# Per-stage reordering in a transformer forward pass: halves of the first modulation, sink column, order of attention work

## The chip, the cores and the metric

The kernel runs on one core of one Trainium2 chip. The metric is the device time of one execution in microseconds (us), the median of several runs. All times below are in us unless ns is written.

## The reference

The input x is 256 tokens of 1024 features, fp32. Two blocks follow one another. Every layer takes a shift, a scale and a gate from a projection of a condition vector c ("ada"): `mod = silu(c) @ ada_w + ada_b`, and then `h = rms_norm(x) * (1 + scale) + shift`, `x = x + gate * f(h)`.

```
stage 0 moba: q,k,v,p,gates = split(h @ w_in); per-head rms norm of q,k; 8 heads; softmax(q k^T + bias) v;
              pooling branch; sigmoid gates; @ w_out
stage 1 conv: causal depthwise conv (3 taps) on h @ w_up; silu(u_g) * u_v; @ w_down
stage 2 ffn : silu(g) * u; @ w2            stage 4, 5, 7: the same with other weights
stage 3 swa : 16 query heads, 4 key heads, window 128, a learned sink logit per head in the softmax's sum
stage 6 fox : 16 heads, causal softmax with a forget gate F_q - F_k added to the logits
```

## The kernel before

**Precision and units.** Each matrix product is made of three fp32r products, hi x hi, hi x lo and lo x hi. Weights come in 215 units of 128 x 2048 fp32 (1 MB), through a ring of five slots (`raw`, `hi`, `lo`). SyncE's queue loads a unit once the unit five before it is used (`unit_done`). ScalarE writes its hi part (L536, inside `split_to`), VectorE the lo part (L972), TensorE waits for lo in `take`. A unit of an attention's input projection holds four tiles of 128 features for 512 columns, so a block of 512 columns takes two units (first and second half of the features) and, for each of two row tiles t of 128 tokens, 8 x 3 matmuls of 512 columns (`block_rows`, L1611 to L1613; one "row" below is one k, three matmuls).

**The order.** Every engine runs one hand-written instruction list. The order within an engine is the order of the program, and semaphores tie the engines. So where a wait stands in a list, all that is behind it on that engine waits too.

**The start.** SyncE loads ident, c, then the first 2048 columns of ada_w in eight pieces of 128 rows (1 MB each, `pro[i]`), x after the third piece, then units 0, 1, 2 and so on. VectorE adds the pieces, weighted by silu(c), into `pro_sum` (`pro_piece`, L1215 and L1218). TensorE transposes `pro_sum` (L1800), VectorE reduces it to columns, adds ada_b and makes `acol` (1 + scale, times the norm's gain). ScalarE forms `hf` = x^T * acol + shift from the transposed normalised x (`modulated`, L576), VectorE splits it into `h_hi` and `h_lo` (`split_h`, L1007, L1009). Then TensorE multiplies: block 0 for t = 0, 1, `turn_block(0)`, block 1 for t = 0 and, with one `turn_block` after each, on to block 2.

**Norms of q and k.** A product of a block and row tile ("e") goes through ScalarE's `block_square`, VectorE's `block_sums`, ScalarE's `block_root` (Sqrt; the exp of the heads needs another activation table, so the two alternate with table loads) or `block_roots` (two at once), VectorE's `block_norm`, TensorE's `turn_block` (transposes to bank S, L1625) and ScalarE's `block_evict` (L689). `logits` of head 8 (`SWITCH`) wait until all are evicted.

**Attention heads.** Step t of each engine's list serves several heads: TensorE `logits(t+1)`, `turn(t-2)` (transposes P, L1666), `values(t-3)` (L1684, L1686); VectorE `max_of(t)` (L1114, L1115, masked logits to P and their maximum), `normalise(t-1)`, for odd t-3 `out_lo` (L1133); ScalarE for odd t-3 `out_hi` (L729), `exps(t)` (L708, L709), `pt_copy(t-2)` (L723). In swa ScalarE makes one more exp for the sink (L712) and VectorE adds it (L1123). TensorE's `logits(h)` wait for the maximum of head h-2, `turn(h)` for the normalised P and the copy of head h-1, `exps` for the maximum. Behind the heads of a step come the row products still to be made (`step_rows`, ROWS_STEP), a `turn_block`, in swa at steps 3 to 8 three idle matmuls (`busy`, L1718), and at steps 10, 13, 14 and 17 a part of the output product (`step_out`, L1446 to L1448). Splits of units stand at fixed steps in ScalarE's and VectorE's lists.

**Ada pieces.** The later modulations are summed inside the stages. GpSimd issues the loads of pieces, and VectorE sums a piece (L930, two sums) at the units of PIECES_AT, TensorE transposes at SUMS_AT, VectorE reduces to columns at COLS_AT (L953 to L961).

## Time and profile before

| | us |
|---|---|
| median of 3 runs | 1488.42 (1484.76 to 1490.22) |
| the profiled execution | 1485.89 |
| its span, first to last instruction | 1484.1 |
| TensorE busy | 1405.3 (95%) |
| VectorE busy | 1085.7 (73%) |
| ScalarE busy | 730.7 (49%) |
| GpSimd busy | 140.7 (9%) |
| mean granted clock of TensorE | 0.983 of 2.4 GHz |

The moba stage reaches to about 206, conv to 413, ffn to 610, swa to 724, two ffn to 1117, fox to 1286, the last ffn to the end. Busy shares are of the span. A wait is the idle time of an engine just before an instruction, with what released it. The granted clock (PEclk) is given as a share of 2.4 GHz: 0.50 is 1.2 GHz. In the profile PE is TensorE, DVE VectorE, ACT ScalarE, POOL GpSimd, SP SyncE.

### The profile page before, as it was taken

What the parts mean: (1) busy time and instruction counts of PE and PEld (TensorE: products, weight loads), DVE (VectorE), ACT (ScalarE), POOL (GpSimd) and SP (SyncE); (2) the same over time, 40 slices, a digit from 0 to 9 for tenths busy, and PEclk for the clock granted to TensorE, in tenths of its full rate; (3) what the DMA queues carried; (4) which work ended last, traced back from release to release, by engine and by line L of the source; (5) the groups of instructions that cost most, each with busy time, mean ns of one, the idle gap of its engine ahead of it and who ended that gap; (6) DMA issues with size and microseconds to landing.
All of it is one profiled execution on the core that took longest, in us unless ns stands there. A gap on an engine that the chain in (4) does not pass through costs nothing.

```text
span 1484.1 us, 18511 instructions
## 1 busy us (share of the span) xinstructions
PE 1405.3 (95%) x7259; PEld 1162.7 (78%) x7259; DVE 1085.7 (73%) x1523; ACT 730.7 (49%) x1033; POOL 140.7 (9%) x199
## 2 busy tenths in 40 slices
PE   2899999999999999998999999999999989999998
PEld 1688988999878888765788887788878755788886
DVE  5878977898979997766578887788886435566444
ACT  3653464444554433776643336443447555553332
POOL 1111001111012220000011110111110000000000
PEclk9899999999999999999999999999999997999999
DMA  9876757788679997350598886788845430475552
GB/s 352 280 223 233 241 170 255 248 279 261 234 253 351 335 345 274 114 170 1 163 311 301 300 300 213 252 303 300 293 156 178 167 113 1 142 255 182 183 183 76
DMA packets 189289, 333.63 MB, mean 225 GB/s; under 512 B 8850, under 2 KB 132478, under 8 KB 188180
## 3 DMA queue, kind: packets, MB, share of 16 engines
q1 hardware_dynamic: 161392, 236.02, 47.0%
q0 software_dynamic: 27232, 96.21, 19.3%
q8 instruction: 58, 0.95, 0.3%
q10 hardware_dynamic: 580, 0.23, 0.1%
q14 instruction: 27, 0.22, 0.0%
HBM read 331.27 MB, written 1.15 MB: 224 GB/s over the span
## 4 chain that ended last, share of the span: by engine, by line
PE 82%; DVE 9%; ACT 5%; issue 2%; DMA 2%; SPq 0%; ACTq 0%; DVEq 0%
PE bank L1483 10%; PE bank L1485 10%; PE bank L1484 10%; PE bank L1446 8%; PE bank L1448 8%; PE bank L1447 7%; PE bank L1378 4%; PE bank L1379 4%; PE bank L1380 4%; DVE lo L972 4%; PE bank L1611 2%; PE bank L1613 2%; PE bank L1612 2%; PE bank L1684 2%; DMA V<-in_ada_w 1%
## 5 line engine op out<-in xcount | busy, mean ns | idle before, releaser
L972 DVE TENSOR_TENSOR lo<-raw,hi 128x2048 fp32r<-128x2048 f32 x215 | 491.0, 2287 | 77.0 <-ACT hi L536 76.4
L536 ACT ACTIVATE hi<-raw 128x2048 fp32r<-128x2048 f32 x215 | 405.6, 1910 | 19.3 <-DMA raw<-in_w_out 12.8
L1483 PE MATMUL bank<-hi,h_hi 128*128 128x512 f32 x704 | 278.1, 395 | 3.6 <-DVE lo L972 2.0
L1485 PE MATMUL bank<-hi,h_lo 128*128 128x512 f32 x704 | 274.5, 390 | 0.0
L1484 PE MATMUL bank<-lo,h_hi 128*128 128x512 f32 x704 | 274.2, 389 | 0.0
L1446 PE MATMUL bank<-hi,o_hi 128*128 128x512 f32 x504 | 204.3, 405 | 11.6 <-DVE lo L972 9.5
L1448 PE MATMUL bank<-hi,o_lo 128*128 128x512 f32 x504 | 197.4, 392 | 0.0
L1447 PE MATMUL bank<-lo,o_hi 128*128 128x512 f32 x504 | 196.9, 391 | 0.0
L648 ACT ACTIVATE KT<-bank 128x256 f32<-128x256 f32 x88 | 33.8, 384 | 312.9 <-PE bank L1485 312.8
L1483 PEld LDWEIGHTS bank<-hi,h_hi 128*128 128x128 f32 x704 | 132.2, 188 | 33.8 <-DVE lo L972 3.9
L1485 PEld LDWEIGHTS bank<-hi,h_lo 128*128 128x128 f32 x704 | 132.1, 188 | 28.1
L1484 PEld LDWEIGHTS bank<-lo,h_hi 128*128 128x128 f32 x704 | 132.3, 188 | 26.2
L1378 PE MATMUL bank<-h_hi,hi 128*128 128x256 f32 x480 | 138.4, 288 | 3.3 <-DVE lo L972 3.3
L1379 PE MATMUL bank<-h_lo,hi 128*128 128x256 f32 x480 | 136.5, 284 | 0.0
L1380 PE MATMUL bank<-h_hi,lo 128*128 128x256 f32 x480 | 136.4, 284 | 0.0
L930 DVE SCALAR_TENSOR_TENSOR ada_sum<-ada,c_act,ada_sum 128x512 f32<-128x512 f32 x156 | 117.1, 751 | 9.3 <-DMA ada<-in_ada_w 2.8
L1446 PEld LDWEIGHTS bank<-hi,o_hi 128*128 128x128 f32 x504 | 95.0, 188 | 34.1 <-DVE lo L972 12.8
L930 DVE SCALAR_TENSOR_TENSOR ada_sum<-V,c_act,ada_sum 128x512 f32<-128x512 f32 x152 | 113.9, 750 | 4.3 <-DVE ada_sum L930 0.5
L492 POOL DMA_DIRECT2D V<-in_ada_w x76 | 54.2, 713 | 637.4 <-DVE ada_sum L930 369.9
L492 POOL DMA_DIRECT2D ada<-in_ada_w x100 | 71.4, 714 | 444.7 <-DVE ada_sum L930 408.8
L1448 PEld LDWEIGHTS bank<-hi,o_lo 128*128 128x128 f32 x504 | 94.8, 188 | 20.9
L1447 PEld LDWEIGHTS bank<-lo,o_hi 128*128 128x128 f32 x504 | 95.2, 189 | 17.5
(215 smaller groups left out, 2001.5 us busy)
## 6 DMA issues: line engine op xcount, KB each, us to landing
raw<-in_ffn_w SPq DMA_DIRECT2D x176, 512.0 KB, 5.3
ada<-in_ada_w POOLq DMA_DIRECT2D x100, 512.0 KB, 6.0
raw<-in_ffn_w SPq DMA_DIRECT2D x44, 1024.0 KB, 6.5
V<-in_ada_w POOLq DMA_DIRECT2D x76, 512.0 KB, 5.9
raw<-in_w_up SPq DMA_DIRECT2D x22, 1024.0 KB, 5.2
raw<-in_w_in SPq DMA_DIRECT2D x16, 1024.0 KB, 7.7
raw<-in_fox_w_in SPq DMA_DIRECT2D x12, 1024.0 KB, 5.2
raw<-in_w_down SPq DMA_DIRECT2D x11, 1024.0 KB, 6.5
```

The costliest lines, as they stand in the source:

```text
L536: nc.scalar.activation(hi[:, n % NS, :], raw[:, n % NS, :], ACT.Copy).then_inc(hi_ready, 1)
L930: nc.vector.scalar_tensor_tensor(acc, in0=src, scalar=c_act[:, col:col + 1], in1=acc, op0=ALU.mult, op1=ALU.add).then_inc(ada_step, 1)
L972: nc.vector.tensor_tensor(lo[:, n % NS, :], raw[:, n % NS, :], hi[:, n % NS, :].bitcast(F32), ALU.subtract).then_inc(lo_ready, 1)
L1378: mm(outp, wh, xh, start=start, stop=False, skip_group_check=True)
L1379: mm(outp, wh, xl, start=False, stop=False, skip_group_check=True)
L1380: return mm(outp, wl, xh, start=False, stop=stop, skip_group_check=True)
L1446: mm(outp, xk_hi, wh[:, k, cut], start=start, stop=False, skip_group_check=True)
L1447: mm(outp, xk_hi, wl[:, k, cut], start=False, stop=False, skip_group_check=True)
L1448: ins = mm(outp, xk_lo, wh[:, k, cut], start=False, stop=stop, skip_group_check=True)
L1483: mm(bank[:, :], xk_hi, wh[:, i, :], start=k == 0, stop=False, skip_group_check=True)
L1484: mm(bank[:, :], xk_hi, wl[:, i, :], start=False, stop=False, skip_group_check=True)
L1485: ins = mm(bank[:, :], xk_lo, wh[:, i, :], start=False, stop=k == KD - 1, skip_group_check=True)
```

## The change

- **Start.** The first shift and scale are made by halves of the features. Each piece is 128 rows by 2 x 512 columns (0.5 MB) and lies in V, QT, TB or ada (none in raw any more, so units 0 to 4 wait for nothing). SyncE loads eight first halves (x after three), unit 0, three second halves, unit 1, five second halves, unit 2 on. The first four units are block 0 half 0, block 1 half 0, block 0 half 1, block 1 half 1. ScalarE's `opened(i)` and VectorE's `split_opened(i)` make h in the order (t 0, half 0), (t 1, half 0), (t 0, half 1), (t 1, half 1). The rows' and biases' transposes stand ahead of `turn_x` on TensorE, and ScalarE's copy to `cols` ahead of `normed`. VectorE's second-half sums stand between the splits.
- **Sink.** P has two more columns, 128 and 385, P being 386 wide with the second part from column 129 (`SECOND`). In swa GpSimd writes -sink there (`sinks`), after the earlier head in that buffer is transposed. The exps cover it, so their accumulated sums hold it. L712 and L1123 are gone. GpSimd's piece loads of stage 4 on come behind `sinks(3)`.
- **Order in swa and fox.** `step_rows` comes after the logits and ahead of `turn`; in fox `turn_block` stands between them too. The fox rows are spread over steps 0 to 8, the last (block 5, t 1) into bank S. Fox norms take roots two at a time, and splits of both stages stand at other steps.
- **Conv.** Pieces are summed at units 5 to 26 (5 and 16 have two) instead of 3 to 28.

The diff's core (left out: the tile definitions, `split_opened`, `pro_piece` and `pro_columns`, which do by half what their forerunners did, and the new column ranges in `max_of` and `normalise`):

```diff
-ROWS_STEP = {"swa": (3, 3, 2), "fox": (8,) * 6}
+ROWS_STEP = {"swa": (3, 3, 2), "fox": (7, 7, 6, 6, 8, 6, 0, 4, 4)}
...
-        from0, over = (2, 26) if n0 > 10 else (3, 27)
+        from0, over = (5, 22) if kind0 == "conv" else (2, 26) if n0 > 10 else (3, 27)
...
-            return (G[0], G[1], M)[(2 * (b - 2) + t) % 3] if KINDS[s] == "fox" else G[t]
+            if KINDS[s] == "fox":
+                return S if (b, t) == (5, 1) else (G[0], G[1], M)[(2 * (b - 2) + t) % 3]
+            return G[t]
...
-            for i in range(KD):
+            for i in range(2 * KD):
...
-                sp.dma_start(pro[i], a["ada_w"][0][P * i:P * (i + 1), 0:2 * D]).then_inc(pro_full[i], 16)
+                if i in (KD, KD + 3):
+                    m = (i - KD) // 3
+                    load(m, *unit_source(0, m))
+                r, half = i % KD, i // KD
+                if half:
+                    sp.wait_ge(pro_step, r + 1)
+                columns = a["ada_w"][0][P * r:P * (r + 1), 0:2 * D].rearrange("p (a b) -> p a b", a=2)
+                sp.dma_start(pro[r].rearrange("p (a b) -> p a b", a=2),
+                             columns[:, :, 512 * half:512 * (half + 1)]).then_inc(pro_full[r], 16)
...
-                    for m in range(NUNITS[kind]):
+                    for m in range(0 if s else 2, NUNITS[kind]):
...
+            def sinks(s):
+                pool.wait_ge(nsink_done, 1)
+                pool.wait_ge(xt_done, 4 * s + 4)
+                for h in range(HEADS[KINDS[s]]):
+                    n = HEAD0[s] + h
+                    if n >= 3:
+                        pool.wait_ge(tr_done, n - 2)
+                    nc.gpsimd.tensor_copy(P_of[n % 3][:, P:P + 2 + T:T + 1],
+                                          nsink[:, h:h + 1].to_broadcast([P, 2])).then_inc(sink_set, 1)
...
+            load_pieces(4)
+            sinks(3)
...
+            def opened(i):
+                t, h = opening(i)
+                act.wait_ge(acol_ready, h + 1)
+                act.wait_ge(xt_done, 2 * t + h + 1)
+                if i >= 2:
+                    act.wait_ge(h_ready, i - 1)
+                src = A[0] if i == 3 else A[2 * t + h]
+                for n in range(4):
+                    k = 4 * h + n
+                    ins = nc.scalar.activation(hf[:, 4 * (i % 2) + n, :], src[:, P * n:P * (n + 1)], ACT.Identity,
+                                               bias=modc[:, 0, k:k + 1], scale=acol[:, 0, k:k + 1])
+                ins.then_inc(hf_ready, 1)
...
-                nc.scalar.activation(pr[:, 0:P], pr[:, 0:P], ACT.Exp, bias=st[:, 2:3], scale=-1.0, accum_out=st[:, 4:5])
-                ins = nc.scalar.activation(pr[:, P:384], pr[:, P:384], ACT.Exp, bias=st[:, 3:4], scale=-1.0,
-                                           accum_out=st[:, 5:6])
+                first, second = FIRST, SECOND
...
-                    ins = nc.scalar.activation(st[:, 6:8], st[:, 2:4], ACT.Exp, bias=sink[:, h:h + 1])
-                ins.then_inc(exp_done, 1)
+                    act.wait_ge(sink_set, h + 1)
+                    first, second = slice(0, P + 1), slice(P + 1, P + 2 + T)
+                nc.scalar.activation(pr[:, first], pr[:, first], ACT.Exp, bias=st[:, 2:3], scale=-1.0, accum_out=st[:, 4:5])
+                nc.scalar.activation(pr[:, second], pr[:, second], ACT.Exp, bias=st[:, 3:4], scale=-1.0,
+                                     accum_out=st[:, 5:6]).then_inc(exp_done, 1)
...
-            modulated(0, 0)
+            opened(0)
+            opened(1)
...
-            modulated(0, 1)
+            opened(2)
+            split_to(2)
+            opened(3)
...
-                        if t in (1, 3, 5, 7):
-                            split_through(s, 7 + (t - 1) // 2)
-                        elif t == 17:
-                            split_through(s, 11)
+                        if t in (7, 10, 12, 14, 17):
+                            split_through(s, 7 + (7, 10, 12, 14, 17).index(t))
...
+                        if 1 <= t < 5:
+                            block_square(s, t + 3)
...
-                        if 2 <= t < 6:
-                            block_root(s, t + 2)
-                        if 1 <= t < 5:
-                            block_square(s, t + 3)
-                        if t in (5, 6):
-                            block_values(s, t - 3)
+                        if t in (2, 4):
+                            block_roots(s, t + 2)
+                        if t in (5, 8):
+                            block_values(s, 2 + t // 8)
...
-                        elif t in (3, 5, 7, 8, 9, 11):
-                            split_through(s, 11 + (3, 5, 7, 8, 9, 11).index(t))
+                        elif t in (3, 7, 8, 10, 12, 14):
+                            split_through(s, 11 + (3, 7, 8, 10, 12, 14).index(t))
...
+            def pro_columns(h):
...
+            pro_columns(0)
+            pro_piece(KD)
...
-            split_h(0, 0)
+            split_opened(0)
+            split_opened(1)
+            for i in range(KD + 1, KD + 4):
+                pro_piece(i)
...
-            split_h(0, 1)
+            for i in range(KD + 4, 2 * KD):
+                pro_piece(i)
+            pro_columns(1)
+            split_opened(2)
+            split_to(2)
+            split_opened(3)
...
-                        if t in (1, 2, 4, 6, 8):
-                            split_through(s, 6 + t // 2)
+                        if t in (5, 8, 11, 13, 15):
+                            split_through(s, 6 + (5, 8, 11, 13, 15).index(t))
...
-                        if 2 <= t < 6:
-                            block_sums(s, t + 2)
+                        if 1 <= t < 5:
+                            block_sums(s, t + 3)
+                        if t < 4:
+                            split_through(s, 8 + t)
+                        elif t in (8, 9, 11, 13, 14):
+                            split_through(s, 12 + (8, 9, 11, 13, 14).index(t))
+                        if t in (2, 4):
...
-                        if t in (0, 1, 3, 4, 6, 8, 9, 10, 12):
-                            split_through(s, 8 + (0, 1, 3, 4, 6, 8, 9, 10, 12).index(t))
+                            block_norm(s, t + 3)
...
-                    w = W0[s] + 2 * b + k // 4
+                    w = unit_of_block(s, b, k // 4)
...
-                        pe.wait_ge(h_ready, 4 * s + 2 * t + k // 4 + 1)
+                        pe.wait_ge(h_ready, 4 * s + 2 * t + k // 4 + 1 if s else 2 * (k // 4) + t + 1)
...
+                        elif r == 7:
+                            pe.wait_ge(bk_ready, N0[s] + len(NORMED[kind]))
...
-                        if r != 2 and before in VALUES[kind]:
+                        if r not in (2, 7) and before in VALUES[kind]:
...
-                if h in (SWITCH, SWITCH + 1) and KINDS[s] == "fox":
-                    pe.wait_ge(v_ready, V0[s] + 3 + h - SWITCH)
+                if h == SWITCH and KINDS[s] == "fox":
+                    pe.wait_ge(v_ready, V0[s] + 3)
...
+                if h == SWITCH and KINDS[s] == "fox":
+                    pe.wait_ge(v_ready, V0[s] + 4)
...
-                    ins = nc.tensor.transpose(turn_bank(h)[:, P * c:P * (c + 1)], P_of[n % 3][:, P * c:P * (c + 1)], ident[:, :])
+                    first = P * c + int(c > 0)
+                    ins = nc.tensor.transpose(turn_bank(h)[:, P * c:P * (c + 1)], P_of[n % 3][:, first:first + P], ident[:, :])
...
-            def attention_step(s, t):
+            def attention_step(s, t, block=None):
...
+                if KINDS[s] != "moba":
+                    step_rows(s, t)
+                if block is not None:
+                    turn_block(s, block)
...
-                    attention_step(s, t)
-                    if t in turns:
-                        turn_block(s, 4 + turns.index(t))
-                    step_rows(s, t)
+                    block = 4 + turns.index(t) if t in turns else None
+                    attention_step(s, t, block if kind == "fox" else None)
+                    if kind == "swa" and t in turns:
+                        turn_block(s, block)
...
-            pe.wait_ge(c_done, 1)
-            for h in range(2):
+            turn_x(0, 0)
+            turn_half(0, 1, 0, A[2])
+            def pro_turn(h):
+                pe.wait_ge(pro_step, KD * (h + 1))
...
-                    if part == 0:
-                        pe.wait_ge(pro_step, KD)
...
-                        first = D * part + 512 * h + P * i
+                        first = D * h + 512 * part + P * i
...
+            pro_turn(0)
...
-                    block_rows(s, 0, 0, 0, KD)
-                    block_rows(s, 0, 1, 0, KD)
+                    block_rows(s, 0, 0, 0, 4)
+                    pe.wait_ge(hf_ready, 1)
+                    turn_half(0, 1, 1, A[0])
+                    block_rows(s, 0, 1, 0, 4)
+                    block_rows(s, 1, 0, 0, 4)
+                    block_rows(s, 1, 1, 0, 4)
+                    pro_turn(1)
+                    block_rows(s, 0, 0, 4, KD)
+                    block_rows(s, 0, 1, 4, KD)
+                    block_rows(s, 1, 0, 4, KD)
...
-                    block_rows(s, 1, 0, 0, KD)
+                    block_rows(s, 1, 1, 4, KD)
...
-                    block_rows(s, 1, 1, 0, KD)
+                    block_rows(s, 2, 0, 0, 4)
...
-                    block_rows(s, 2, 0, 0, KD)
+                    block_rows(s, 2, 0, 4, KD)
...
```

## Rows read from the trace of the kernel before

**Rows 1.** The page: busy time, granted clock in 40 slices, costliest groups.
```profile
PE 1405.3 (95%) x7259; PEld 1162.7 (78%) x7259; DVE 1085.7 (73%) x1523; ACT 730.7 (49%) x1033; POOL 140.7 (9%) x199
...
PEclk9899999999999999999999999999999997999999
...
L972 DVE TENSOR_TENSOR lo<-raw,hi 128x2048 fp32r<-128x2048 f32 x215 | 491.0, 2287 | 77.0 <-ACT hi L536 76.4
```
**Rows 2.** TensorE's waits: line, released by, us in total, times, longest.
```profile
PE bank L1666 <- ACT work L723: 7.7, 7, 3.4
PE bank L1611 <- DVE lo L972: 5.2, 1, 5.2
...
PE bank L1655 <- DVE stat L1115: 3.2, 1, 3.2
```
**Rows 3.** Windows at the start: length, busy of each engine, clock, DMA.
```profile
37.90:42.60 4.70, 0.00 (x0) 0.00 (x0) 4.53 (x7) 3.77 (x7) 1.97 (x3) 0.50 1.05 389
42.60:45.20 2.60, 2.52 (x6) 2.09 (x7) 2.57 (x3) 2.23 (x7) 0.42 (x1) 0.50 0.98 346
45.20:54.90 9.70, 9.70 (x43) 7.89 (x42) 9.21 (x12) 5.64 (x8) 0.71 (x1) 0.98 0.62 199
```
**Rows 4.** Timeline of the start: start, us, engine, line, idle before.
```profile
21.72 2.35 DVE L1218 SCALAR_TENSOR_TENSOR pro_sum<-raw,c_act,pro_sum 128x2048 f32<-128x2048 f32 x1 [3.44 <-DMA raw<-in_ada_w]
...
31.91 2.35 DVE L1218 SCALAR_TENSOR_TENSOR pro_sum<-ada,c_act,pro_sum 128x2048 f32<-128x2048 f32 x1 [0.22 <-DMA ada<-in_ada_w]
...
36.86 1.51 ACT L576 ACTIVATE tn<-bank,modc,acol 128x128 f32<-128x128 f32 x4 [0.22 <-DVE acol L1241]
...
79.50 0.50 PE L1650 MATMUL bank<-KT,QT 64*128 64x128 f32 x4
```
**Rows 5.** Timeline of the conv stage, TensorE's waits and VectorE ahead.
```profile
253.76 0.35 PE L1378 MATMUL bank<-h_hi,hi 128*128 128x256 f32 x1 [1.02 <-DVE lo L972]
...
381.95 1.54 DVE L930 SCALAR_TENSOR_TENSOR ada_sum<-V,c_act,ada_sum 128x512 f32<-128x512 f32 x2
...
395.11 0.69 DVE L953 TENSOR_REDUCE modc<-bank 128x4 f32<-128x512 f32 x1
...
402.00 0.50 PE L1446 MATMUL bank<-hi,o_hi 128*128 128x512 f32 x1 [2.03 <-DVE lo L972]
```
**Rows 6.** Windows of conv's and swa's low clock; timeline of ScalarE in swa.
```profile
217.60:219.80 2.20, 0.00 (x1) 0.00 (x1) 1.20 (x3) 2.20 (x7) 0.00 (x0) 0.97 0.00 0
219.80:223.00 3.20, 3.20 (x15) 3.20 (x16) 2.33 (x3) 2.44 (x3) 0.00 (x0) 0.50 0.00 0
665.70:669.40 3.70, 3.66 (x14) 2.35 (x14) 3.63 (x14) 1.49 (x7) 0.00 (x0) 0.65 0.00 0
...
649.59 0.28 ACT L712 ACTIVATE stat<-stat,sink 128x2 f32<-128x2 f32 x1
...
660.57 1.90 ACT L536 ACTIVATE hi<-raw 128x2048 fp32r<-128x2048 f32 x1
```
**Rows 7.** GpSimd's groups by line: busy us, mean ns, idle before.
```profile
L499 POOL MEMSET f_rows<- 68x4096 f32 x1 | 3.5, 3550 | 0.0
...
L1925 POOL MEMSET const-float32-0.0<- 128x1 f32 x1 | 0.1, 98 | 0.2 <-issue 0.2
```
**Rows 8.** Fox: windows at 1.2 GHz, TensorE's step pitch, ScalarE's table load.
```profile
1204.80:1209.60 4.80, 4.75 (x11) 3.78 (x12) 1.76 (x8) 0.99 (x4) 0.00 (x0) 0.51 0.00 0
1225.60:1245.10 19.50, 19.48 (x52) 10.72 (x52) 8.99 (x26) 10.15 (x20) 0.00 (x0) 0.53 0.00 1
...
1222.29 1.28 ACT L708 ACT_TABLE_LOAD   x1
1223.59 0.40 ACT L708 ACTIVATE work<-work,stat 128x128 f32<-128x128 f32 x1
...
1249.00 0.49 PE L1655 MATMUL bank<-KT,QT 64*128 64x128 f32 x2
...
1251.88 0.48 PE L1655 MATMUL bank<-KT,QT 64*128 64x128 f32 x2
```

More of the change, by code:

```diff
@@ L188, in build @@
         A, G, M, S = banks[0:4], banks[4:6], banks[6], banks[7]
[L190 to L191 removed]
+        P_of = [work[:, 386 * n:386 * n + 386] for n in range(3)]
+        PT_of = [work[:, 1158 + 384 * n:1542 + 384 * n] for n in range(2)]
+        FIRST, SECOND = slice(0, P), slice(P + 1, P + 1 + T)
         hid_hi = o_hi[:, 0:6, :].rearrange("p (a b) t -> p a b t", a=3)
@@ L293, in conv_bank, with unit_of_block, opening @@
             return G[half] if j else A[2 + half]
+        def unit_of_block(s, b, half):
+            return W0[s] + (2 * half + b if KINDS[s] == "moba" and b < 2 else 2 * b + half)
+        def opening(i):
+            return i % 2, i // 2
         def product_bank(s, b, t):
@@ L363, in unit_source @@
                 if m < 6:
-                    c = BLOCKS[kind][m // 2]
-                    return w_in[:, 4 * (m % 2):4 * (m % 2) + 4, 512 * c:512 * (c + 1)], 4
+                    b, half = (m % 2, m // 2) if m < 4 else (2, m % 2)
+                    c = BLOCKS[kind][b]
+                    return w_in[:, 4 * half:4 * half + 4, 512 * c:512 * (c + 1)], 4
                 if m < 16:
```

91 lines of the change are left out of this document (47 added, 44 removed).

## The prediction

> **What bounds it now.** I read the page's busy table and clock line first [rows 1]: TensorE is busy for 95% of the span, so the time is its work plus its waits plus what runs at 1.2 instead of 2.4 GHz. Next the waits of TensorE [rows 2]: beside the start they sit in few places, on VectorE's split of a unit (L972), on ScalarE's copy L723 and on VectorE's max. Last the engine windows around each wait, for the granted clock. Everywhere else TensorE has no gap, so an edit is worth what it does to four places: the start, the end of the conv stage, the swa attention, the fox attention. The program executed in 1485.89 around a span of 1484.1; the median of the runs shown is 1488.42, 2.5 more.
>
> **1. The start.** Before, TensorE idles from 37.9 to 42.6, does 6 matmuls in 2.6 at 1.2 GHz, then one per 0.226 at 2.4 GHz (43 in 9.7) [rows 3]. The 48 matmuls that the change brings forward (first halves of blocks 0 and 1, both row tiles) equal in number the first 48 of before, done at 54.9 (the next instruction comes 0.5 later, on a wait); logits start at 79.50 [rows 4]. After the change:
> - First-half pieces are 0.5 MB. On the same queue before, the fourth piece of 1 MB was there at 21.72 (with x before it 5 MB) and the eighth at 31.91 (9 MB) [rows 4]. Eight halves and x are 5 MB, so they land at 21.7; both weight units and the second halves, 11 MB in all, at about 37 to 38 by the 2.55 per MB between those rows.
> - A sum over 1024 columns is half of 2.35 [rows 4], 1.2. From the end of the last sum (34.3) to ScalarE's first use of acol (36.86) before is 2.6 [rows 4]; so acol of half 0 comes at 22.9 + 2.6 = 25.5.
> - VectorE then has in line piece 8 (1.2), the lo of unit 0 (2.29 [rows 1]), and the cast and split of a quarter of h (512 columns each, estimated at a quarter of 2.29 apiece: 1.1): 25.5 + 1.2 + 2.3 + 1.1 = 30.1, and TensorE starts near 30.6 instead of 42.7. Three pieces and the lo of unit 1 end at 37.6, four more pieces at 42.4. TensorE spends about 3.4 at 1.2 GHz, so ends its 48 matmuls and the moved turn at about 43.5 to 44.
> - Only now, in program order, comes pro_turn(1). Then acol 2.6, ScalarE's opened(2) 1.5 [rows 4], hi of unit 2 1.9 [rows 6], lo 2.3 [rows 1]: 51.6 to 52.3. The idle stretch of over 7 puts the next 8 matmuls at 1.2 GHz (1.7 lost).
> - From there four products come 2.7 apart where before they were 5.5 apart. VectorE has norm chain 2.0, piece 1.3, lo 2.3 for each of them, and its order is not changed: turn_block(2) waits about 2 for it. Logits start at about 79.0 instead of 79.5. **Gain 0.5**, bounds -7 (all 48 at 1.2 GHz: 48 x 0.2 = 9.6, less the slack) to +5 (VectorE never late).
>
> **2. The conv stage.** 24 pieces (two sums of 0.75 each) spread from unit 5 to 26 instead of 3 to 28. In line before the last late lo (wait 2.03 at 402.00) VectorE has run without a gap from 379.7, with one piece (1.54) and one column sum with its two small followers (1.0) [rows 5]; both now come earlier, 2.5 off a chain that is 2.03 late. The wait of 1.02 at 253.76 goes likewise: two pieces less ahead of it (3.0), and the doubled one at unit 5 stands behind it. The mid-stage has cover: two pieces fewer at either end are one more per ten units of some 6 each, against VectorE's idle share there; if that cover were gone it costs 1.5 once. **Gain 3.0**, bounds 0 to 4.
>
> **3. The swa attention.** TensorE waits 3.4 from 662.3 [rows 2], and then runs 3.4 at 1.2 GHz (3.7 at a mean of 0.65) [rows 6]. ScalarE's line before it: the pair of roots, its table load, a split of 1.90 at 660.57, out_hi, the table back, exp, copy [rows 6]. The split moves to step 7: wait 1.1 to 1.5. The shortest wait after which the clock fell is 2.2, at 217.6 [rows 6], and the 2.0 at 402.0 left it at 2.4 GHz, so the stretch at 1.2 GHz goes too: 2.3 (the split and an exp) off the wait, 1.7 for the clock (half of 3.4). The exp for the sink (L712, 0.28, adding 0.19 in line) [rows 6] and VectorE's sum leave each head's chain; three later waits are each released by the copy behind it: 3 x 0.2 = 0.6. The splits now at steps 8 to 15 fall where VectorE is half idle; each puts 2.3 ahead of the next head's max, whose consumer is a full step of 2.1 to 5 away. **The added wait**: ScalarE's exps(h) waits for GpSimd's sink column; queued behind it are pt_copy and all later splits of ScalarE, and TensorE's turn waits on these. The column is released by the same transpose as VectorE's max (0.7 to 0.8), so a copy of up to 0.8 is free. No row has this copy; below, GpSimd's write of one column takes 0.098, above, its fill of 4096 columns 3.55 [rows 7]; two elements are nearest to the first. GpSimd's piece loads for stage 4 now queue behind the sinks until near 705; the values arrive by 712 and are wanted after 735: nothing. **Gain 4.6**, bounds 1 to 6.
>
> **4. The fox attention**, the largest. Its step 4 wait of 5.2 and the 11 matmuls after it at 1.2 GHz (4.8 instead of 2.5); its step 6 wait of 3.2 and then 19.5 at 1.2 GHz [rows 8]. These 52 instructions are four steps of 13; the same 13 take 2.88 at 2.4 GHz (1249.00 to 1251.88) [rows 8], so 19.5 - 11.5 = 8.0 is lost, and 0.9 on the first output product behind them.
> - The 5.2: VectorE held the lo of unit 11 behind block_norm, which waited for ScalarE's table change. Now lo 10 and 11 are at steps 2 and 3, and roots are taken two at a time. +5.2, +2.3 for the clock.
> - New: (4,1) in step 3 needs the first norm: from turn(0) copy 0.4, square 0.6, sum 0.65, lo 2.3, norm 0.9, handovers 0.2 = 5.0, beside logits 1.6 and 4 row tiles 2.7: -0.7.
> - The wait of logits(8) stays: values(3) is the last of step 6, then out_hi 0.3, exps 1.0, copy 0.4, evict 0.6 = 2.3. Before the same line held a table load (1.28) [rows 8] but a turn_block beside it: 3.2 to 2.4, +0.8. That is just over the 2.2 after which the clock fell, so it falls, but now 12 dense matmuls follow in each of steps 7 and 8, and dense work ended the fall at 1209 within 4.3. I take 5.2 at 1.2 GHz, between one and two of the shortest stretches seen (3.4): -2.6. The 8.9 of before is saved.
> - Row products put ahead of turn cost no work of TensorE, only order.
>
> 5.2 + 2.3 + 8.9 + 0.8 - 0.7 - 2.6 = **13.9**, bounds 6 to 19.
>
> On the table load the rows show 1.28 and the exp 0.02 behind it [rows 8]. The Trainium skill ("ScalarE: Activation LUTs", What ACT_TABLE_LOAD costs) adds a drain of 1.38 to each change. By it the wait at logits(8) would shrink by 2.66 to 0.5, the clock would not fall, and the time would be the better case below; the rows speak against it.
>
> **Sum.** 0.5 + 3.0 + 4.6 + 13.9 = 22.0. 1485.9 - 22.0 = 1463.9 as one execution, 1466.4 against the median; I say 1466.
>
> **Rivals.**
> - A, as above: 1466.
> - B, the early start backfires: the 48 matmuls stay at 1.2 GHz, pro_turn(1) behind them is 7 later. For it: TensorE has idled most of the first 30. Against: after 42.6 the clock rose within 2.6 of dense work. 1473.
> - C, the clock stays low past logits(8): 24 matmuls at 0.2 more and three bare steps at 2.0 more are 10.8 instead of 2.6. For it: 19.5 of such steps without recovery [rows 8]. 1474.
> - D, the change does not do what it says: row tiles ahead of turn only move each wait (turn and values still need ScalarE, now later), and fox keeps its 3.2 and its long low stretch. Gain 8 to 9: 1480.
> - E, the wait at logits(8) is under 2.2, clock never falls: 1461.
> - F, slower: the sink column. If GpSimd's copy of two elements takes c, each of 16 heads pays c - 0.8 on a line that TensorE follows. It decides (over 7.4 slower than before) from c = 0.8 + (22.0 + 7.4)/16 = 2.6, at 2.8: 1491 and, with the clock falling at each such wait, 1498. For it: VectorE's lo of 2.29 with two inputs runs in this stretch, and the fill of 3.55 [rows 7]. Against: 0.098. The Trainium skill ("GPSIMD Engine Reference", 1. Specifications) has the two engines share their SBUF interfaces, with contention when VectorE has two inputs in SBUF; by that a copy could stand behind one lo, in 5 of 16 heads, which are late by that lo anyway.
>
> **Chances.** A 0.50, B 0.12, C 0.13, D 0.10, E 0.11, F 0.04. Likeliest: 1466. Range 1457 to 1480 takes in E, B, C and D with A's bounds added. A measurement tells some 0.5% (7.4) from no change: faster than 1481 is 0.89, D's upper end and parts of B and C together give same 0.07, slower 0.04.
>
> **What would show it.** Right: first L1611 near 30.6; a hole of 7 before the second halves; logits of moba within 1 of 79; no wait at the last conv units; no low clock in swa; in fox no wait on lo, one wait of about 2.4 at head 8, then under 7 at 1.2 GHz; fox attention 101 to 103 instead of 115.5. Wrong: waits of exps on GpSimd; turn_block(2) of moba waiting over 2.2 with a fall behind it; a second low stretch in fox.

## The result, and the profile after

The changed kernel takes 1482.8 us (median of 9 runs, 1479.89 to 1484.86) against 1486.16 for the kernel before (9 runs beside them): a ratio of 0.9973, 95% interval 0.996 to 0.9985. That is 3.4 less, where 22 were forecast, and outside the range (1457 to 1480). The interval leaves out 1, so the gain is real, but small. The profiled execution has a span of 1481.7 against 1484.1, which is 2.4 less.

First the page of the changed kernel: busy time, granted clock, and the group of the splits; they answer to [rows 1].

```profile
PE 1406.0 (95%) x7259; PEld 1163.7 (79%) x7259; DVE 1085.6 (73%) x1515; ACT 720.2 (49%) x1011; POOL 147.1 (10%) x215
...
PEclk9899999999999999999999999999999999899999
...
L1021 DVE TENSOR_TENSOR lo<-raw,hi 128x2048 fp32r<-128x2048 f32 x215 | 490.9, 2287 | 88.0 <-ACT hi L569 87.1
```

TensorE's work is what it was, so the difference lies in waits and clock. Its waits (released by, us in total, times, longest), to be held against [rows 2]:

```profile
PE bank L1748 <- ACT work L771: 9.9, 9, 3.8
...
PE bank L1690 <- DVE lo L1021: 7.1, 1, 7.1
...
PE bank L1734 <- DVE stat L1174: 2.9, 2, 2.3
```

The fox wait of 5.2 on the split is gone. In its place stand a hole of 7.1 at the start, which was forecast, and one of 3.8 before a transpose, which was not. The timeline of TensorE (start, us, idle before it) gives the marks by which these 2.4 are split over the stages:

```profile
33.66 0.76 PE L1690 MATMUL bank<-hi,h_hi 128*128 128x512 f32 x1 [5.27 <-DVE h_lo L1068]
...
55.70 0.79 PE L1690 MATMUL bank<-hi,h_hi 128*128 128x512 f32 x1 [7.08 <-DVE lo L1021]
...
83.68 0.50 PE L1729 MATMUL bank<-KT,QT 64*128 64x128 f32 x4
...
145.19 0.55 PE L1451 MATMUL bank<-h_hi,hi 128*128 128x256 f32 x1 [2.30 <-DVE lo L1021]
...
257.54 0.35 PE L1451 MATMUL bank<-h_hi,hi 128*128 128x256 f32 x1 [0.90 <-DVE lo L1021]
...
405.28 0.50 PE L1522 MATMUL bank<-hi,o_hi 128*128 128x512 f32 x1 [1.52 <-DVE lo L1021]
...
667.16 0.87 PE L1748 MATMUL bank<-ident,work 128*128 128x128 f32 x3 [1.50 <-ACT work L771]
...
716.24 0.47 PE L1522 MATMUL bank<-hi,o_hi 128*128 128x512 f32 x1 [1.02 <-DVE o_lo L1189]
...
1162.31 0.48 PE L1734 MATMUL bank<-KT,QT 64*128 64x128 f32 x2
...
1189.97 0.47 PE L1690 MATMUL bank<-hi,h_hi 128*128 128x512 f32 x1 [0.45 <-DVE std L1155]
...
1215.28 0.46 PE L1734 MATMUL bank<-KT,QT 64*128 64x128 f32 x2 [2.35 <-DVE stat L1174]
...
1262.03 0.87 PE L1748 MATMUL bank<-ident,work 128*128 128x128 f32 x3 [3.79 <-ACT work L771]
...
1274.09 0.47 PE L1522 MATMUL bank<-hi,o_hi 128*128 128x512 f32 x1 [1.02 <-DVE o_lo L1189]
```

For the same instructions before, the trace has 79.50, 140.94, 402.00, 714.51, 1160.68 and 1276.15. So by matched marks, in us gained:

| part | forecast | profiled execution | how |
|---|---|---|---|
| start, to the last gap of moba | +0.5 | -4.25 | 140.94 to 145.19 |
| conv | +3.0 | +1.0 | to the turn of the gate ahead of swa, 627.04 and 630.32, so -3.28; 0.5 of it between the two waits, 148.24 and 147.74 apart |
| swa | +4.6 | +1.55 | from that turn to the first wait of the output product: 87.47, 85.92 |
| fox attention | +13.9 | +3.7 | first logits to that wait: 115.47, 111.78 |

The rest, 0.4, is spread over the stages between. Each term came out lower than forecast. The granted clock answers to [rows 6, 8]; windows of the changed kernel (length, TensorE busy, clock, DMA share, GB/s):

```profile
52.60:59.40 6.80, 3.69 (x9) 0.50 0.74 228
667.00:670.40 3.40, 3.24 (x12) 0.51 0.00 0
1165.30:1168.70 3.40, 3.40 (x8) 0.51 0.50 190
...
1216.60:1220.00 3.40, 3.40 (x9) 0.50 0.00 0
...
1233.60:1237.00 3.40, 3.40 (x10) 0.51 0.02 5
1260.90:1271.10 10.20, 8.13 (x22) 0.50 0.09 30
```

Before, fox had two stretches at 1.2 GHz, around the windows of [rows 8]: 6.8 from 1202.7 and 20.5 from 1226.6, 27.3 in all. Both are gone, but four others have come in that stage, the last four rows here, 20.4 in all. The longest lies around the new wait of 3.79.

### The profile page after: what moved, and what is told of

It reads as the page before. It is cut to its first block, busy times and chain, and to the rows that moved or that the text cites. A ratio compares the mean times of both kernels' runs of the same rounds, so it can differ in the third digit from the quotient of the medians.

```text
span 1481.7 us, 18530 instructions
## 1 busy us (share of the span) xinstructions
PE 1406.0 (95%) x7259; PEld 1163.7 (79%) x7259; DVE 1085.6 (73%) x1515; ACT 720.2 (49%) x1011; POOL 147.1 (10%) x215
## 3 DMA queue, kind: packets, MB, share of 16 engines
HBM read 331.27 MB, written 1.15 MB: 224 GB/s over the span
## 4 chain that ended last, share of the span: by engine, by line
PE 84%; DVE 8%; ACT 4%; issue 2%; DMA 1%; ACTq 1%; SPq 0%; DVEq 0%
PE bank L1559 10%; PE bank L1561 10%; PE bank L1560 10%; PE bank L1522 8%; PE bank L1524 7%; PE bank L1523 7%; PE bank L1451 4%; PE bank L1452 4%; PE bank L1453 4%; DVE lo L1021 3%; PE bank L1690 3%; PE bank L1691 2%; PE bank L1692 2%; PE bank L1766 2%; PE bank L1570 1%
## 5 line engine op out<-in xcount | busy, mean ns | idle before, releaser
L1523 PEld LDWEIGHTS bank<-lo,o_hi 128*128 128x128 f32 x504 | 95.5, 189 | 17.6
```

Of the source, the lines that this page charges most:

```text
L1523: mm(outp, xk_hi, wl[:, k, cut], start=False, stop=False, skip_group_check=True)
```

## The experiments

Two things are to be explained: why the start lost 4, and why fox gained a quarter of its term. A sum of the marks can mislead, since the clock shifts with them, so parts were undone or mended one at a time. The text set off ahead of each result was written before that run; "theory 1" and "rival" mean the explanations named in it.

**The start undone (start_undone).** All of the change but its start. Part of the undoing:

```diff
-            for i in range(2 * KD):
+            for i in range(KD):
...
-            opened(0)
-            opened(1)
+            modulated(0, 0)
```

> The changed kernel with the whole start of the kernel before (pieces of 1 MB over all columns, shift and scale by row tile, blocks one after the other); conv, swa and fox as changed. Theory 1, the start itself costs what the marks show (the last gap before moba's attention is at 145.19 instead of 140.94, 4.25 late, and nothing later is caught up): this kernel takes 4.0 to 4.5 less than the changed one, span about 1477.4, that gap at 140.9, conv's last wait 1.5 as now. Rival, the late start is a shift that the conv stage gives back anyway (the lead there went from +4.25 to +3.27 by itself): only some 3 less, span 1478.5, and conv's waits longer than now.

1478.39 (1476.07 to 1479.58; ratio to before 0.9944, interval 0.9932 to 0.9957), 4.4 less than the changed kernel; moba's last gap is at 141.17. Theory 1 holds: the start is a loss that nothing later gives back. Over all profiles that gap stands at 144.99 to 146.34 with the changed start as it was made (4 kernels) and at 140.89 to 142.43 with the old one (7 kernels), 4.0 apart in the mean.

**Unit 2's split first (hi2_first).**

```diff
-            opened(2)
             split_to(2)
+            opened(2)
```
(on ScalarE; on VectorE likewise ahead of `pro_columns(1)`, and the first piece of the gates a unit later)

> The changed kernel, with the split of unit 2 ahead of the second halves of the features: on ScalarE before opened(2), on VectorE before pro_columns(1) (it idles 2.12 there), and the first piece of the gates one unit later. Theory 1: the hole of 7.08 before 55.70 is a chain turn, sum, scale, opened(2), hi 1.9, lo 2.3, whose last two links need nothing of it; TensorE starts the second halves at 52.7 to 53.0 instead of 55.70 and moba's attention starts 2.5 to 3 earlier: span about 1479. Rival: VectorE is the bound from there on (it has norm, piece and lo for each product that comes 2.7 apart), so the hole only moves to the turns of the blocks: at 52.7 as well, but attention less than 1 earlier, span 1481.

1480.35 (0.9961, interval 0.9948 to 0.9973), 2.45 less; the hole is 4.23 and ends at 53.19, logits start at 81.23 instead of 83.68, moba's gap is at 142.74. The 2.5 gained at the hole arrive whole at the attention: VectorE's later line isn't the bound there (the wait at turn_block(2) only goes from 2.09 to 2.30), and the rival falls. This is read from the traces, since the intervals of the two times overlap.

**The first half's sums turned before x (turn_first)**, on top of that:

```diff
-            turn_x(0, 0)
-            turn_half(0, 1, 0, A[2])
             pro_turn(0)
+            turn_x(0, 0)
+            turn_half(0, 1, 0, A[2])
```

> hi2_first, and TensorE turns the first half's sums (pro_turn(0)) before the 12 transposes of x instead of behind them. Theory 1, TensorE's own order holds the first scale: these sums are ready at 23.5 and their turn starts at 26.47, so the scale comes at 26.8 instead of 29.42, the first product at 31.0 instead of 33.66, and the attention of moba 2 to 2.6 earlier than in hi2_first (its last gap at 140.5 instead of 142.74). Rival 1: the second half's pieces are bound by their loads, so the second chain starts where it did, TensorE idles longer before it, and less than 1 is left. Rival 2: the engine does its first 48 matmuls at 1.2 GHz for longer, which takes 1 to 2 back.

1481.2 (0.9964, interval 0.9951 to 0.9977). The first product comes 1.8 earlier than in hi2_first (32.03, 33.78), the second halves 0.9 later (54.05, 53.19), and moba's gap too (143.60, 142.74): rival 1. Timelines of this kernel:

```profile
32.03 0.77 PE L1690 MATMUL bank<-hi,h_hi 128*128 128x512 f32 x1 [2.71 <-DVE h_lo L1068]
...
45.27 1.92 ACT L569 ACTIVATE hi<-raw 128x2048 fp32r<-128x2048 f32 x1 [10.56 <-DMA raw<-in_w_in]
...
47.22 2.29 DVE L1021 TENSOR_TENSOR lo<-raw,hi 128x2048 fp32r<-128x2048 f32 x1 [2.74 <-ACT hi L569]
...
54.05 0.76 PE L1690 MATMUL bank<-hi,h_hi 128*128 128x512 f32 x1 [7.26 <-DVE h_lo L1068]
```

VectorE had come to the end of its pieces earlier, and then stood for 2.74 before unit 2, whose load only arrives at 45.27. The second sums waited behind it in VectorE's line. So whether unit 2's split belongs ahead of the second sums depends on when its load and they are there.

**The start mended (new_start).** On top of turn_first, `pro_columns(1)` is put ahead of `split_to(2)` on VectorE again, and

```diff
-                    block_rows(s, 1, 1, 0, 4)
                     pro_turn(1)
+                    block_rows(s, 1, 1, 0, 4)
```
with the mended fox and conv below.

> best2 with the changed start instead, mended by what the runs showed: the first half's sums turned before x, ScalarE's split of unit 2 before opened(2), VectorE's behind the second scale (it waited 2.74 for ScalarE and the load there in turn_first), and the second half's sums turned one row tile earlier. Theory 1: the last piece's sum ends at 44.4, so turn 44.5, sums 46.5, scale 46.7, opened(2) 48.2, split 48.9, quarter of h 50.0: second halves from 50.1 instead of 54.05 (turn_first) and 55.70 (the changed kernel); moba's last gap at 140.5 to 141.5, level with the start of before, and 1472.7 within 1.5. Rival 1: the blocks' norm chain on VectorE bounds what follows, so half of the 4 comes back at the turns of the blocks: gap at 142.5, 1474.5. Rival 2: the shorter hole keeps the clock at 2.4 GHz there (it fell at 52.6 in the changed kernel), another 1.7 to 3.4 less: 1470.

1472.16 (1469.16 to 1473.18; 0.9905, interval 0.989 to 0.992). Timeline of TensorE:

```profile
44.42 1.09 PE L1882 MATMUL bank<-ident,pro_sum 128*128 128x128 f32 x8 [2.24 <-DVE pro_sum L1276]
...
50.28 0.47 PE L1690 MATMUL bank<-hi,h_hi 128*128 128x512 f32 x1 [0.43 <-DVE h_lo L1068]
...
68.51 0.66 PE L1704 MATMUL bank<-ident,std 128*128 128x128 f32 x4 [2.30 <-DVE std L1155]
...
140.86 0.36 PE L1451 MATMUL bank<-h_hi,hi 128*128 128x256 f32 x1 [2.30 <-DVE lo L1021]
```

The second halves start at 50.28, 5.4 before the changed kernel's, logits at 79.35 and the gap at 140.86: level with the old start and no better. The same kernel with the old start (best2, below) takes 1472.27. TensorE waits 2.24 for the last sum of the pieces and 2.30 at a turn of the blocks. So the idea of halves brought nothing in the best order tried; as made, it cost 4.

**The late split of fox (fox_split).** The wait of 3.79 is read off the timelines of the changed kernel. VectorE and ScalarE at step 14:

```profile
1257.64 2.29 DVE L1021 TENSOR_TENSOR lo<-raw,hi 128x2048 fp32r<-128x2048 f32 x1 [2.63 <-ACT hi L569]
1259.85 0.28 DVE L1173 CUSTOM_DVE_ANT_0 work<-bank,mask 128x128 f32<-128x128 f32 x1
...
1260.52 0.40 ACT L759 ACTIVATE work<-work,stat 128x128 f32<-128x128 f32 x1 [2.91 <-DVE stat L1174]
...
1261.42 0.46 ACT L771 ACTIVATE work<-bank 128x384 f32<-128x384 f32 x1
```

ScalarE's copy before the turn of head 14 stands behind the exps of head 15, these behind head 15's max, and the max behind the lo of the 17th unit, which belongs to the next stage.

```diff
-                        elif t in (8, 9, 11, 13, 14):
-                            split_through(s, 12 + (8, 9, 11, 13, 14).index(t))
+                        elif t in (8, 9, 11, 13, 16):
+                            split_through(s, 12 + (8, 9, 11, 13, 16).index(t))
```

> The changed kernel, with VectorE's split of the 17th unit (the next stage's first) behind step 16 of the fox attention instead of step 14; ScalarE's half of it stays. Theory 1: that split (1257.64 to 1259.85) holds head 15's max, so the copy before the turn of head 14 comes 3.8 late and the clock falls for 10.2. Without it max at 1257.6, exps 1258.3, copy 1259.2: the wait falls from 3.79 to 1.5 or 1.6, 2.2 less, and if the clock stays up another 5 of the 10.2: span 1474.5. Rival 1: the clock falls all the same after a wait of 1.5 (it did at 667 in swa after 1.50): only 2.2 to 3.5 less, span 1478.5. Rival 2: the split behind step 16 now holds the last output split, and step_out of the last unit waits 2 for it: span 1480 or more.

1475.25 (1472.9 to 1475.73; 0.9921, interval 0.9907 to 0.9934): 7.5 less than the changed kernel for one step number. TensorE there:

```profile
1160.76 0.49 PE L1734 MATMUL bank<-KT,QT 64*128 64x128 f32 x2
...
1257.40 0.52 PE L1748 MATMUL bank<-ident,work 128*128 128x128 f32 x3 [0.77 <-ACT work L771]
...
1265.79 0.47 PE L1522 MATMUL bank<-hi,o_hi 128*128 128x512 f32 x1 [1.02 <-DVE o_lo L1189]
```

The wait is 0.77, less than the 1.5 I expected, and the clock doesn't fall behind it (1.00 over the window from 1254 to 1266). The attention is 105.03 long instead of 111.78. Theory 1, and a little more.

**Both at once (best1)**: the old start, and fox's split moved to step 16.

> Both corrections seen so far in one kernel: the start of the kernel before, and VectorE's split of the 17th unit behind step 16 of the fox attention. Theory 1, the two are independent: start_undone took 4.4 off the changed kernel (1478.39 against 1482.8) and fox_split 7.5 (1475.25), so 1470.9. Rival, part of either was the clock, which falls in other places when the work is shifted (start_undone has no stretch at 1.2 GHz at 1165 and 1233 of the fox attention, the changed kernel has): anything from 1468 to 1474.

1473.52 (0.9919, interval 0.9905 to 0.9932), 1.7 under fox_split and not 4.4: the rival. With 4 and 5 runs that each spread over 3, this is only just clear of the noise. The two traces show what the clock does to such a sum. The old start puts moba's gap 2.56 earlier (142.43 against 144.99), but behind it best1 runs 3.4 at 1.2 GHz from 142.6 and fox_split doesn't, so at the wait of 2.22 ahead of conv's products 1.06 is left (221.26, 222.32), and 0.98 at the first logits of fox (1159.78, 1160.76). In fox the clock then favours best1 by 1.57. The spans end up 2.5 apart. The fox code, and its two waits of 2.35 and 0.56, are the same in every kernel with the split at one place. Its length from the first logits is not. Mean granted clock over that stretch, in windows of three kernels with the moved split (fox_split, best1 and new_start, in this order):

```profile
1160.80:1265.80 105.00, 98.40 (x418) 0.95 0.26 87
```
```profile
1159.80:1263.20 103.40, 96.89 (x417) 0.97 0.26 89
```
```profile
1157.40:1263.70 106.30, 99.73 (x417) 0.94 0.26 86
```

103.4 at a mean clock of 0.97, 105.0 at 0.95, 106.3 at 0.94 (best2 103.5 at 0.97, busy_in_wait 105.1 at 0.95): the same instructions, 3 us apart by where the clock falls. With the split at step 14 six kernels are 109.0 to 112.1 long, at 0.94 to 0.91; the kernel before is 115.4 at 0.88. The means are 110.7 and 104.7, so the split cost 6.0, not the 6.75 of the one pair. Of this 3.0 is the wait (3.79 to 0.77); the other 3.0 goes with less time at 1.2 GHz, 9.5 in the mean and not 17.6.

**The conv line alone (conv_alone)**, on the kernel before:

```diff
-        from0, over = (2, 26) if n0 > 10 else (3, 27)
+        from0, over = (5, 22) if kind0 == "conv" else (2, 26) if n0 > 10 else (3, 27)
```

> The kernel before with the one line of the change that spreads the pieces of the conv stage (units 5 to 26 instead of 3 to 28). My prediction gave this 3.0: the last wait 2.03 and the one of 1.02 both gone. The trace of the changed kernel shows them at 1.52 and 0.90 and a gain of 0.98 over the stage. Theory 1, that is what the line is worth: the two waits 1.5 and 0.9, gain 0.6 to 1.0 of some 1484. Rival, the line is worth its 3.0 and the changed start, which moved the loads by 4.25, took 2 of it: the two waits under 0.5 and a gain of 2.5 to 3.

1486.61 against 1486.17, ratio 1.0 (interval 0.9991 to 1.0009): nothing in the time. The waits are 0.94 and 1.52, and from one to the other it is 147.73 long (before 148.24), 0.5. Theory 1. VectorE and ScalarE ahead of that last wait:

```profile
395.68 1.02 ACT L617 ACTIVATE QT<-bank,cols 128x256 f32<-128x256 f32 x2 [1.33 <-PE bank L1380]
...
396.74 1.65 DVE L1039 SCALAR_TENSOR_TENSOR QT<-bank,cols,QT 128x255 f32<-128x255 f32 x4 [0.85 <-ACT QT L617]
...
400.29 4.49 DVE L972 TENSOR_TENSOR lo<-raw,hi 128x2048 fp32r<-128x2048 f32 x2
```

VectorE now idles for 0.85 in the line that [rows 5] showed without a gap, until ScalarE has copied TensorE's last product. The piece and the sum taken out of it made room, and the next bound came after 0.5. One unit more split before that (conv_ahead), on both engines:

```diff
-                split_to(last_up + 2 if j else last_up + 1)
+                split_to(last_up + (3 if j == FIT - 1 else 2) if j else last_up + 1)
```

> conv_alone, and in the last step of the conv stage both engines split one unit more before the second taps. Theory 1: what is late there is no longer VectorE's line but a chain from TensorE: its last product is copied by ScalarE at 395.68, VectorE (0.85 idle) then has 1.65 of taps and 1.8 of product and casts, and only behind them the split that TensorE waits for until 402.63. With the split done in that idle time the wait is for the casts, at 401.8: 0.7 or 0.8 instead of 1.52. Rival 1, the unit isn't there yet: ScalarE waits for its load before the copies, and the wait of TensorE is 1.5 or more. Rival 2, VectorE's idle 0.85 doesn't hold a split of 2.29, and the casts come 1.5 later in line: the wait is 1.5 too. Too small for the times; the wait in the trace tells.

```profile
399.90 0.47 PE L1446 MATMUL bank<-hi,o_hi 128*128 128x512 f32 x1 [0.66 <-DVE o_lo L1054]
```

The wait is 0.66, on the cast: theory 1. From 253.02 to 399.90 it is 146.88, 1.4 less than before. The whole time was nevertheless 1488.32, 0.13% above before (ratio interval 1.0003 to 1.0023). The trace doesn't explain this: it has 10.2 at 1.2 GHz in swa (662.7 to 672.9), where the kernel before has 3.4, but its execution took 1485.36, 3 under this kernel's median. The cause stays open.

In best2 the same edit stands on best1:

> best1 (the start of before, the moved split of the fox attention; 1473.52) with the same edit of the last conv step. Theory 1: 0.8 less, 1472.7, spans 1470.1, unless the clock falls in another place, which is worth 1.7 either way. Rival: no change, 1473.5, if the load of the unit is the bound.

1472.27 (0.9914, interval 0.99 to 0.9928), 1.25 under best1: no more than the spread of the runs (1469.34 to 1476.44). The wait is 0.67, as in conv_ahead.

**The two parts of swa.** The sink as before (sink_undone), cut to its core:

```diff
-                    act.wait_ge(sink_set, h + 1)
+                    ins = nc.scalar.activation(st[:, 6:8], st[:, 2:4], ACT.Exp, bias=sink[:, h:h + 1])
```

> The changed kernel with the sink of the swa attention as before: an exp of its own on ScalarE (0.28) and a sum on VectorE for each head, no copies on GpSimd, no gap column in the probabilities. Theory 1: the copies of 2 elements take 0.19 and are free, three of them last 2.09, 1.50 and 0.73 because a split of VectorE runs (they end with it), but those heads wait for that same split anyway; undoing them costs three times 0.2, so the swa stage ends 0.6 later than in the changed kernel. Rival 1, the held copies cost: the wait of 0.68 at 684.77, behind the copy that ended at 684.09, goes away, and the stage is 0.3 or more shorter. Rival 2, neither is on the path: less than 0.2 either way. The whole time is the same within 0.1% in every case; the trace tells them apart.

1483.51 (0.9986, interval 0.9977 to 0.9995). The stage is 88.44 instead of 85.92. Its waits add up to 8.5 instead of 7.6, the copy's being 1.69, 1.15 and 1.14 instead of 1.50, 0.96 and 0.79; the other 1.6 goes with a second stretch of 3.4 at 1.2 GHz, from 687.9. So the sink is worth 0.9 in waits, more than the 0.6 of the forecast: theory 1. Whether the added exp brings the fall of the clock was not tried. GpSimd's copies in the changed kernel:

```profile
663.19 0.19 POOL L523 COPY work<-nsink 128x2 f32<-128x2 f32 x1 [2.79 <-PE bank L1748]
668.10 2.09 POOL L523 COPY work<-nsink 128x2 f32<-128x2 f32 x1 [4.72 <-PE bank L1748]
...
683.36 0.73 POOL L523 COPY work<-nsink 128x2 f32<-128x2 f32 x1 [2.94 <-PE bank L1748]
...
691.92 1.50 POOL L523 COPY work<-nsink 128x2 f32<-128x2 f32 x1 [4.89 <-PE bank L1748]
```
```profile
667.86 2.29 DVE L1021 TENSOR_TENSOR lo<-raw,hi 128x2048 fp32r<-128x2048 f32 x1
```

Three of them last until VectorE's lo ends (670.15, 684.04, 693.38), the other thirteen take 0.18 to 0.22.

The splits as before (swa_splits_undone):

```diff
-                        if t in (7, 10, 12, 14, 17):
-                            split_through(s, 7 + (7, 10, 12, 14, 17).index(t))
+                        if t in (1, 3, 5, 7):
+                            split_through(s, 7 + (t - 1) // 2)
+                        elif t == 17:
+                            split_through(s, 11)
```

> The changed kernel with the splits of the swa attention where they were before (ScalarE steps 1, 3, 5, 7 and 17, VectorE 1, 2, 4, 6, 8). Theory 1: the move of one ScalarE split of 1.9 away from the table loads is all that shortened the wait of 3.39 to 1.50; undone, the wait is 3.2 to 3.4 again and the later waits of 0.7 to 1.1 shrink by little, so the swa stage is 1.3 to 1.9 longer. Rival: the later places of the splits cost what the early wait gains (waits of 0.68, 0.79 and 0.95 at 684.77, 707.85 and 710.12 are new), so the stage is less than 1 longer. On the clock: if it falls after 1.5 just as after 3.4, the stretch at 1.2 GHz is 3.4 long in both and the clock is no part of the difference; my prediction had given 1.7 to it.

1480.77 (0.9965, interval 0.9953 to 0.9977); the stage is 87.11, 1.2 longer, with a wait of 2.40 instead of 1.50 and 6.8 at 1.2 GHz instead of 3.4. The waits behind it are 0.9 shorter in all (the 0.79 at 707.85 isn't there). In waits the rival holds: what the early wait gains by the new places, 0.9, later ones take back. The 1.2 goes with the clock, which neither had as part of the difference, and lies between their ranges. Theory 1 missed the wait: it expected 3.2 to 3.4. With the splits as before it is 2.40 and not 3.39, so the move of the splits is only 0.9 of the 1.9 by which this wait shrank.

**The clock in swa (busy_in_wait).** In all eight profiles with this wait of 1.50 the clock was at 1.2 GHz for 3.4 behind it. To see whether the wait does it, six idle matmuls fill it, in best2:

```diff
-                        busy(3)
+                        busy(9 if t == 4 else 3)
```

> best2 with 9 instead of 3 idle matmuls behind step 4 of the swa attention: 6 more (0.23 each, 1.4 in all) just ahead of the wait of 1.50 that stood at 661.10, behind which TensorE ran 3.4 at 1.2 GHz. They put off the logits of the next head by 1.4, and that head's max comes later than that anyway. Theory 1, the clock falls for the wait: with it filled, the turn starts when it did, the wait is 0.1 to 0.3 and the stage (from the gate's turn at 624.30 to the output product at 710.20, 85.90) is 84.2, 1.7 shorter. Rival, it falls for the thin steps ahead (4.61 busy of 6.1 before the wait), or for something else: 3.4 at 1.2 GHz all the same and 85.9. The time would be 1470.6 or 1472.3.

1470.21 (1467.06 to 1471.91; 0.9894, interval 0.9878 to 0.9911), the lowest median of all. It is 2.1 under best2, but the two intervals overlap, and the profiled span is 1.1 longer than best2's (1468.6, 1467.5), since fox is 1.6 longer there by its clock. The stage decides: it is 84.36 (625.56 to 709.92) instead of 85.90, which it was within 0.1 in all eight, with 0.1 of a wait and no fall:

```profile
659.08 2.34 PE L1747 MATMUL bank<-h_hi 128*128 128x512 f32 x9
...
662.39 0.52 PE L1691 MATMUL bank<-ident,work 128*128 128x128 f32 x3
```
```profile
661.80:665.20 3.40, 3.28 (x19) 1.00 0.00 0
```

Theory 1: with the wait filled the clock stays up, and matmuls of no use pay in this stage. That it fell for the wait alone isn't shown, as the added work also makes the thin steps around it fuller.

## Why the prediction was wrong

**The start (forecast +0.5, bounds -7 to +5; measured -4).** The chain behind the second turn was right: 8.1 forecast (43.5 to 44, to 51.6 to 52.3), 8.1 measured (47.59 to 55.70). So were the hole of over 7 and the wait of 2 at turn_block(2) (2.09 at 74.41). TensorE and VectorE ahead of them:

```profile
21.21 2.71 PE L1872 MATMUL bank<-tn,rel 33*8 33x384 f32 x4 [0.78 <-ACT cols L811]
23.85 2.82 PE L1506 MATMUL bank<-ident,work 128*128 128x128 f32 x12
26.47 1.91 PE L1885 MATMUL bank<-ident,pro_sum 128*128 128x128 f32 x8
...
29.42 0.16 DVE L1290 SCALAR_TENSOR_TENSOR acol<-modc,cols 128x4 f32<-128x4 f32 x1
...
47.59 1.03 PE L1885 MATMUL bank<-ident,pro_sum 128*128 128x128 f32 x8
```

The step that failed is "acol of half 0 comes at 22.9 + 2.6 = 25.5". It came at 29.42. I took the 2.6 from a kernel in which the turn of the sums was next in TensorE's line; in the new order the 4 transposes of rows, 4 products of the bias and 12 transposes of x stand ahead of it: the first goes at 19.31, when a load lets it, and from 21.21 to 26.47 they run without a gap, the bias in 2.71 and x in 2.82, while the sums were complete at 23.5. Everything behind came 3 to 4 late, and VectorE's line carried it on. The working named VectorE's queue item by item, and TensorE's not at all. With the sums turned first, acol came at 27.79 (turn_first) and 27.44 (new_start), although the sums were complete later there (24.73, 24.14). So the order cost at least 1.6 to 2.0 of the 3.9. It isn't all: from complete sums to ScalarE's first use of acol it took 3.3 and 3.5 in these two, not 2.6. The end of the working held: with its order mended, new_start has its logits at 79.35 (forecast 79.0). Rival B had the sign (pro_turn(1) late, by 7 where the start lost 4), but another mechanism: only the first 12 products ran at 1.2 GHz (clock 0.51 from 32.0 to 38.9), not 48.

**Conv (+3.0, bounds 0 to 4; +0.5 to 1.0).** Failed: "2.5 off a chain that is 2.03 late". VectorE's line was one of two chains that end there; the other, TensorE's product, ScalarE's copy, VectorE's taps, was only 0.5 shorter. The 1.02 went to 0.90 only.

**Swa (+4.6, bounds 1 to 6; +1.55).** The wait came out at 1.50, as forecast (1.1 to 1.5), but in part by luck: all of the fall was put on the split of 1.90 and an exp, and of the 1.9 by which it shrank the splits account for 0.9 and the sink for 0.2. What brought the rest, the new order of the row products or anything else, was not tried. The sink came out at 0.9. Failed is the 1.7 for the clock: "the shortest wait after which the clock fell is 2.2" made a threshold of two rows. The clock fell after 1.50, and filling the wait took the fall away. The wait of 1.52 at the end of conv, between dense products, left the clock up, so the length of a wait alone doesn't decide. And the later splits were given nothing, "whose consumer is a full step of 2.1 to 5 away"; two waits behind them, 0.68 and 0.79, took 0.9.

**Fox (+13.9, bounds 6 to 19; +3.7).** Right: the 5.2 went, the new one is 0.45 (forecast 0.7), the wait at head 8 is 2.35 (forecast 2.4) and the clock falls there. What failed is a term that isn't in the sum: the split that the change moves from step 12 to step 14. I priced the moves of the early splits and let the late ones pass. Steps 14 and 15 hold no row tiles and few products, so a lo of 2.29 ahead of the max isn't hidden: 6.0 of the missing 10.2 by the runs. With it mended, the stage is 104.7 in the mean, 10.7 gained. Another 1.1 is that the changed kernel's own stage is over the mean of its six. The last 3 weren't taken apart. They lie in the range of the clock: the mended stages are 103.4 (12 gained) to 106.3 long by where it falls, with 6.8 to 13.6 at 1.2 GHz, and the forecast had 5.2 behind head 8 and no other fall.

**The other rivals.** D had fox keep its 3.2 and its long stretch at 1.2 GHz behind head 8; the wait is 2.35 and the stretch 3.4, so C and E fall with it. F, the sink on GpSimd: its mechanism is real but small. (By its own rule, c = 2.8 gives 16 x 2.0 = 32, so 1498 without any fall of the clock; its 1491 doesn't come out of it.) The copies wait out VectorE's lo, up to 2.09, in 3 of 16 heads, and the max in line behind the lo is no earlier. The wait next to one of them is 0.68 against 0.50 in sink_undone, but the one behind it is 0.57 against 0.75, so the pair is 1.25 either way. That the copies wait agrees with the Trainium skill ("GPSIMD Engine Reference", 1. Specifications), by which the two engines contend when VectorE reads two inputs from SBUF.

**The range.** The low ends of the four terms were -7, 0, 1 and 6; the execution had -4.25, 0.5 to 1.0, 1.55 and 3.7, so fox fell below its own bound, and the other three came out in the lower half of theirs. All four missed to the same side, and I had let only one or two at a time go wrong. The base moved as well: the kernel before took 1486.16 over nine runs, not the 1488.42 of three, which made the miss in the time smaller than that in the gain.

## What to carry to other kernels

For a step that moves, write out the line of every engine up to it, item by item, TensorE's too, and price every split in its new place against how full that step is: one split of 2.3 in a bare step cost 6, more than most of the gains. Where several chains end at a wait, a cut in the latest is worth only its distance to the second latest. And where the clock falls behind a wait that can't be removed, try matmuls of no use in it: 1.4 of them gave back 1.5 in the stage. Before an edit is credited with 1 to 3, compare the clock of the stages in both traces.

## What the runs showed of the hardware

- The clock: a wait of 1.50 among thin steps brought 3.4 at 1.2 GHz in eight of eight profiles, 1.52 among dense products none. The same wait of 2.30 before moba's attention was followed by 3.4 at 1.2 GHz in nine of the fourteen profiles; in the other five the clock stayed up. In fox, the same code with the same waits was at 1.2 GHz at different places and for different lengths, worth 3 us of 105. The Trainium skill ("TensorE: Matmul & The Clock Gate", What's actually happening) has the activity monitor run freely rather than start with the kernel; the profiles, one of each kernel, are consistent with that, in that the falls come at other places when the start shifts by a few us.
- GpSimd's copy of 128 x 2 takes 0.19, and up to 2.09 (2.17 in best1) where it starts while VectorE's subtraction of two SBUF tiles runs: it then ends within 0.06 of it. One that started 0.1 ahead of the subtraction took 0.24 (hi2_first).
- A sum over 1024 columns on VectorE takes 1.28, over 2048 it took 2.35 [rows 4]: halving costs 0.2 for each pair.
